# Summing four gated branches: the adds move from VectorE to GpSimd

### Which function is being tuned?

```python
ys = jnp.stack([y_a, y_b, y_c, y_d], axis=2)
branches = jnp.einsum('bsnc,ncd->bsnd', ys, w_branch)
gates = jax.nn.sigmoid(gate_raw.reshape(bsz, s, N_BRANCH, D_MODEL).astype(jnp.float32)).astype(xn.dtype)
merged = jnp.sum(gates * branches, axis=2)
return merged @ w_out
```

### Which lines change?

In each of the eight steps VectorE now multiplies the gate with the branch in place, in the gate's own tile, and makes the low part after the multiply instead of ahead of it. VectorE's add into `XN` is gone. GpSimd adds the four products of a half: the first add takes the products of branches 0 and 1 and writes `XN`, the next two add branches 2 and 3 to it. GpSimd waits for the multiply of each branch, and for its own add before. The last add of the second half tells TensorE that the merged rows are ready. A semaphore that GpSimd counts up is renamed.

```diff
@@ gpsimd
             load(CTX, a["ctx_2"][0].rearrange("(t p) d -> p t d", p=P), "ctx_in")
             norm_roots("ctx")
+            for half in range(2):
+                m = XN[:, :, half * COL:(half + 1) * COL]
+                for n in range(1, 4):
+                    for k in ((0, 1) if n == 1 else (n,)):
+                        p = step["branch"] + 4 * half + k
+                        pool.wait_ge(freed[p % 2], 2 * (p // 2) + 2)
+                    if n > 1:
+                        pool.wait_ge(sem("pool_written"), 2 + 3 * half + n - 1)
+                    ins = nc.gpsimd.tensor_tensor(m, both_gates(half) if n == 1 else m, both_gates(2 * n + half), ALU.add)
+                    if (half, n) == (1, 3):
+                        ins.then_inc(rows_ready, TT)
+                    else:
+                        ins.then_inc(sem("pool_written"), 1)
             norm_roots("x2")
@@ vector
             for half in range(2):
                 for n in range(4):
                     p = step["branch"] + 4 * half + n
-                    lo_to(*[("branch", 0, 3), ("branch", 1, 0), ("branch", 1, 1), ("branch", 1, 2), ("branch", 1, 3), ("kc", 0, 0),
-                            ("kc", 0, 1), ("kc", 0, 2)][4 * half + n])
@@
                     g = both_gates(2 * n + half)
-                    m = XN[:, :, half * COL:(half + 1) * COL]
-                    if n == 0:
-                        V_.tensor_tensor(m, g, both_banks(p), ALU.mult).then_inc(freed[p % 2], 2)
-                    else:
-                        V_.tensor_tensor(TMP, g, both_banks(p), ALU.mult).then_inc(freed[p % 2], 2)
-                        dve.wait_ge(freed[p % 2], 2 * (p // 2) + 2)
-                        ins = V_.tensor_tensor(m, m, TMP, ALU.add)
-                        if half == 1 and n == 3:
-                            ins.then_inc(rows_ready, TT)
-                        else:
-                            link(ins)
+                    V_.tensor_tensor(g, g, both_banks(p), ALU.mult).then_inc(freed[p % 2], 2)
+                    lo_to(*[("branch", 0, 3), ("branch", 1, 0), ("branch", 1, 1), ("branch", 1, 2), ("branch", 1, 3), ("kc", 0, 0),
+                            ("kc", 0, 1), ("kc", 0, 2)][4 * half + n])
                     if half == 1 and n in (1, 2):
                         half_low("ctx", 0, TF_C, n - 1)
```

More of the change, by code:

```diff
@@ L709, in norm_roots @@
                     root(rs[:, j:j + 1])
-            pool.memset(half_root[:, :], -0.5).then_inc(sem("exponent_and_pad"), 1)
-            pool.memset(XC, 0.0).then_inc(sem("exponent_and_pad"), 1)
-            pool.wait_ge(sem("exponent_and_pad"), 2)
+            pool.memset(half_root[:, :], -0.5).then_inc(sem("pool_written"), 1)
+            pool.memset(XC, 0.0).then_inc(sem("pool_written"), 1)
+            pool.wait_ge(sem("pool_written"), 2)
             for n in POOL_ROWS:
@@ L877, in spatial_turn @@
                 last.then_inc(sem("consts_turned"), 1)
-            pe.wait_ge(sem("exponent_and_pad"), 2)
+            pe.wait_ge(sem("pool_written"), 2)
             for n in range(FIRST_CLOCK):
@@ L2053, in _ @@
             pair_wait(dve, p + 1, 0)
-            dve.wait_ge(sem("exponent_and_pad"), 2)
+            dve.wait_ge(sem("pool_written"), 2)
             dve.wait_ge(freed[p % 2], 2)
```

### Where does the old version spend its time?

The page is one execution under the profiler, slowest core; times in us unless marked ns, Lnnn a source line. Parts: engine busy times, 40 slices in busy tenths (PEclk is TensorE's granted clock), DMA queues, the critical chain, the costliest instruction groups (busy, mean ns, idle before and its releaser), DMA issues.

```text
span 966.4 us, 13610 instructions
## 1 busy us (share of the span) xinstructions
PE 930.9 (96%) x5393; PEld 711.5 (74%) x5393; DVE 622.5 (64%) x869; ACT 422.8 (44%) x629; POOL 89.4 (9%) x76
## 2 busy tenths in 40 slices
PE   8999999989999999999999999999999999999995
PEld 7998788768999999998899966767776344444332
DVE  4658778787667777766889957876656233423334
ACT  5546962764454434445734435565325212212112
POOL 6001000000000000000000054544100000000000
PEclk9999999999999999999999999999999999999999
DMA  9845798644667788766585772224796999999993
GB/s 337 283 146 184 253 333 298 226 132 150 229 223 281 264 291 270 266 208 215 183 313 205 259 261 87 87 88 164 271 380 263 369 421 421 419 421 419 420 419 126
DMA packets 80182, 255.75 MB, mean 265 GB/s; under 512 B 4587, under 2 KB 8402, under 8 KB 66674
## 3 DMA queue, kind: packets, MB, share of 16 engines
q1 hardware_dynamic: 77792, 249.72, 69.9%
q0 software_dynamic: 1760, 4.82, 1.6%
q10 hardware_dynamic: 562, 0.27, 0.1%
HBM read 253.75 MB, written 1.05 MB: 264 GB/s over the span
## 4 chain that ended last, share of the span: by engine, by line
PE 64%; DVE 17%; DMA 9%; ACT 5%; issue 3%; POOL 1%; SPq 0%; DVEq 0%; ACTq 0%
PE gemm_ps L1296 10%; PE gemm_ps L841 6%; PE gemm_ps L842 6%; PE gemm_ps L843 6%; PE gemm_ps L837 5%; PE gemm_ps L839 5%; PE gemm_ps L838 5%; PE gemm_ps L1342 4%; DVE w_lo L493 4%; DMA ring<-in_w_in_dram 3%; DMA arena<-in_w_exp_up_dram 3%; PE mix_ps L837 2%; PE mix_ps L838 2%; PE mix_ps L839 2%; DVE ring L2012 2%
## 5 line engine op out<-in xcount | busy, mean ns | idle before, releaser
L487 ACT ACTIVATE w_hi<-ring 128x1024 fp32r<-128x1024 f32 (+2 forms) x222 | 226.3, 1035 | 228.2 <-PE gemm_ps L843 75.0
L493 DVE TENSOR_TENSOR w_lo<-ring,w_hi 128x1024 fp32r<-128x1024 f32 (+2 forms) x202 | 236.0, 1190 | 108.9 <-ACT w_hi L487 107.7
L841 PE MATMUL gemm_ps<-acts,w_hi 128*128 128x256 f32 x640 | 183.5, 287 | 6.9 <-DVE acts L2034 2.9
L842 PE MATMUL gemm_ps<-acts,w_hi 128*128 128x256 f32 x640 | 182.6, 285 | 0.0
L843 PE MATMUL gemm_ps<-acts,w_lo 128*128 128x256 f32 x640 | 182.5, 285 | 0.0
L837 PE MATMUL gemm_ps<-w_hi,acts 128*128 128x512 f32 (+2 forms) x448 | 174.2, 389 | 3.7 <-DVE w_lo L493 2.7
L839 PE MATMUL gemm_ps<-w_hi,acts 128*128 128x512 f32 (+2 forms) x448 | 169.7, 379 | 0.0
L838 PE MATMUL gemm_ps<-w_lo,acts 128*128 128x512 f32 (+2 forms) x448 | 169.4, 378 | 0.0
L841 PEld LDWEIGHTS gemm_ps<-acts,w_hi 128*128 128x128 f32 x640 | 124.2, 194 | 8.4 <-DVE acts L2034 3.1
L842 PEld LDWEIGHTS gemm_ps<-acts,w_hi 128*128 128x128 f32 x640 | 124.2, 194 | 0.3
L843 PEld LDWEIGHTS gemm_ps<-acts,w_lo 128*128 128x128 f32 x640 | 124.3, 194 | 0.0
(11 more groups left out here) (385 smaller groups left out, 1308.0 us busy)
## 6 DMA issues: line engine op xcount, KB each, us to landing
ring<-in_w_in_dram SPq DMA_DIRECT2D x56, 1024.0 KB, 5.8
ring<-in_w_mod_dram SPq DMA_DIRECT2D x32, 1024.0 KB, 5.3
late_ring<-in_w_exp_down_dram SPq DMA_DIRECT2D x22, 1024.0 KB, 18.3
ring<-in_w_ffn_in_dram SPq DMA_DIRECT2D x20, 1024.0 KB, 7.3
late_ring<-in_w_exp_up_dram SPq DMA_DIRECT2D x18, 1024.0 KB, 13.2
late_ring<-in_w_exp_gate_dram SPq DMA_DIRECT2D x16, 1024.0 KB, 15.4
ring<-in_w_ffn_out_dram SPq DMA_DIRECT2D x11, 1024.0 KB, 5.8
ring<-in_w_exp_gate_dram SPq DMA_DIRECT2D x10, 1024.0 KB, 16.1
```

Of the source, the lines that this page charges most:

```text
L487: nc.scalar.activation(part(w_hi, u), raw_unit(u), ACT.Copy).then_inc(hi_made, 1)
L493: eng.tensor_tensor(part(w_lo, u), raw_unit(u), part(w_hi, u), ALU.subtract).then_inc(lo_made[unit["maker"]], 1)
L841: mm(dst, wh, xh, start=a_, stop=False, skip_group_check=True)
L842: mm(dst, wh, xl, start=False, stop=False, skip_group_check=True)
```

### What were the times without the change?

| | us |
|---|---|
| time, median of 3 runs (lowest to highest) | 970.5 (968.64 to 970.89) |
| profiled execution, own time | 968.18 |
| its span in the profile | 966.4 |
| TensorE (PE) busy | 930.9 (96%) |
| VectorE (DVE) busy | 622.5 (64%) |
| ScalarE (ACT) busy | 422.8 (44%) |
| GpSimd (POOL) busy | 89.4 (9%) |

### Faster or slower?

The kernel needs nearly the same time, 0.28% more.

The changed kernel takes 971.08 us (median, 966.29 to 974.58) against 968.09 us (965.89 to 971.07) of the kernel before, run beside it: ratio 1.0028, 95% interval 1.0015 to 1.0041. The ratio is an estimate over the executions and not the quotient of the two medians. By the ratios the changed kernel is 2.7 and 1.2 us slower, and the second interval also holds no change; the forecast was 970.3 against 970.5, no change.

The account below looks back on a forecast made before the run. The prediction took VectorE to pace TensorE in the stage from 190 to 224 us. Relief and mutual holding with GpSimd came to 2 us gained to 1.7 lost at the turn, against 970.5 us: 970.3 us, between 966.5 and 973.5.

Parts of the forecast that it names:

- VectorE paces the stage: Stage from 190 to 224 us: VectorE paces TensorE; the next product starts at 217.31, when the seventh multiply frees its banks.
- Without contention: Same stage, no hold: seventh multiply ends 3.6 us earlier, merged rows at 219.7 not 223.3, 965.6 us in all; faster 0.28.
- The two engines hold each other: Same stage: each GpSimd add covers one multiply (1.22 us) and holds VectorE another 1.1 to 1.2, nearly the add removed.
- The merged rows come between 0.9 us earlier and 3.0 later: End of the stage, with the hold both ways: merged rows at 222.4 to 226.3 us, against 223.3 before.
- Against the old turn: TensorE's turn of the merged rows, at 224.63 us before: 2 us gained to 1.7 lost; same 0.49.
- the slower case: GpSimd wins each alternation, last add ends at 226.3, TensorE's idling lowers its clock longer: some 3.5 us, 974.0; chance 0.23.

### Why was the prediction wrong?

The main cause of the outcome: GpSimd's adds and VectorE's subtracts, which both read two operands from SBUF, shut each other out. Moving the adds took 7.4 us from VectorE and gave back 5.6 us as longer subtracts (a low part took 1.65 us on average in place of 1.22, at worst 2.91; the split of the context's rows up to 3.42), and the last add, on the path, took 3.20 us on GpSimd in place of 1.23. With the adds back on VectorE, and only the new order of multiplies and low parts kept, the kernel took 965.01 us against 968.65 (ratio 0.9967). With GpSimd filling a scratch tile for about as long, reading nothing and leaving out the sum, it took 964.78 us (0.9962). The change itself measured 1.0028 and, a second time, 1.0012.

Point by point, with times in the stage counted in each trace from the cast of the fourth branch's rows, which opens it:

- *VectorE paces the stage, and the product after it starts when the seventh multiply frees its banks.* Right: that multiply ended at 216.38 us and the product began at 216.48. From the stage's start that is 2.0 us earlier than before; 1 to 3 were forecast.
- *Without contention the seventh multiply ends and the merged rows come 3.6 us earlier, and the kernel gains 4.9 us (965.6 us).* Right in size: with fills in place of adds the multiply ended 3.6 us earlier, the rows came 4.0 us earlier, and the kernel took 3.9 us less than the kernel before (964.78 against 968.65).
- *The two engines hold each other, both ways, 1.1 to 1.2 us of VectorE for each add.* Right in kind, and a little too much in size: 5.6 us for six adds, 0.9 each on average, but uneven, since five operations of VectorE bore it, by 0.1 to 2.2 us each. The forecast took it from a subtract on GpSimd that lasted 2.77 us in place of 2.36 when it began beside a VectorE operation with two SBUF inputs.
- *The merged rows come between 0.9 us earlier and 3.0 later.* They came 0.9 us later.
- *Against the old turn that is 2 us gained to 1.7 lost, so the time stays, at 970.3 us.* This step failed. The turn (TensorE's turning of the merged rows) did begin 0.3 us earlier, but the sum ended there: it put what TensorE's clock does to the turn at nothing and left it to the slower case. In the trace of the kernel before, the low clock fell on the product ahead of the turn, so that the turn began 1.3 us after its rows were ready:

```profile
218.00:222.00 4.00, 4.00 (x24) 0.58 0.61 249
```

In the change the product came earlier, TensorE then idled 3.00 us for the last add, and the low clock (0.60 granted from 226 to 230 us) fell on the turn, which lies on the path: 3.34 us in place of 1.91, and the output projection began 1.1 us later than before. With spare products in that idle stretch the turn took 1.94 us and the time was 968.49 against 968.65 us (0.9999); that is clear of noise against the first timing of the change (1.0028, from 1.0015), not against the second (1.0012, from 0.9996). In a second trace of the change the clock fell earlier, the turn took 1.94 us, and the projection began 0.3 us earlier than before.

That 971.08 us lies close to the 970.3 forecast is luck: the forecast counted from 970.5 us, and the kernel before took 968.09 beside the change.

What stays open is the size of the loss. In the stage the change was 1.1 us later in one execution and 0.3 earlier in another, while the ratios say 2.7 and 1.2 us. Of the 4.7 us between the spans of the two first traces (971.1 and 966.4), 1.1 lie in the stage and the rest outside it: the stage began 1.1 us later, and 2.5 us came in the routing of the second block, some 490 us behind it, where 12.31 us in place of 9.78 passed from a run of 24 small products to the first product of the experts. The windows there (us, TensorE busy, granted clock, DMA share, GB/s), first the kernel before, then the change:

```profile
730.00:735.00 5.00, 4.24 (x17) 0.67 1.02 421
735.00:740.00 5.00, 4.88 (x33) 1.00 0.47 195
```

```profile
730.00:735.00 5.00, 5.00 (x20) 0.60 1.02 418
735.00:740.00 5.00, 5.00 (x15) 0.50 0.97 403
```

The same stretch took 10.83 us in the second trace of the change and 10.84 with the adds back on VectorE, so no trace ties it to the change. With only the last add moved back to VectorE the projection began 2.0 us earlier in the one trace there is, but the time was 969.13 against 968.65 us (1.0006). One trace is one execution, and the clock falls at other places in others; how its falls share out over executions was not measured.

### What carries over to other kernels?

Before handing elementwise work from VectorE to GpSimd, look at what VectorE does meanwhile: here its operations that read two tensors from SBUF were held by GpSimd's reads, and most of the relief came back as longer operations (5.6 of 7.4 us). The hold did not appear as a wait; it showed as one form of instruction with two durations (1.21 and 2.91 us). And try the parts of a change one at a time: here one part alone, the multiply in place and ahead of the low part, gained 0.33%.

### What was not expected of the hardware?

By the durations, a GpSimd add that was already waiting was served before VectorE's next queued operation: at 217.43 us a split with two SBUF inputs followed a low part without a gap, yet it ended only 1.08 us after the add that had begun at 216.45 and ended at 219.77. The two engines took turns, so that each stretched the other (GpSimd's adds averaged 3.10 us, VectorE's held operations took up to 3.42).

Nearly the same idling, 1.89 us ahead of the product, was followed by a fall of TensorE's clock in one execution of the changed kernel (0.81 granted from 214 to 218 us, 0.76 from 218 to 222) and not in another (full from 214 to 222 us). Which work the low clock then falls on moved the start of the projection by 1.4 us with the very same instructions.
